# Issuing the plain transposes of a hybrid decoder step in TensorE's transpose mode

### What does this kernel compute?

```python
q, k, v, o, ig, fg, glu_v, glu_g, g_a, g_b = jnp.split(rmsnorm(x, mix_g) @ w_in, IN_SPLITS, axis=-1)
# per head and chunk:
s = jnp.einsum('bhtk,bhsk->bhts', q, k) * jnp.exp(D - m_t[..., None])
num = w_inter[..., None] * jnp.einsum('bhvk,bhtk->bhtv', C, q) + jnp.einsum('bhts,bhsv->bhtv', s, v)
h = num / jnp.maximum(jnp.abs(den), jnp.exp(-m_t))[..., None]
C_new = g_inter[..., None, None] * C + jnp.einsum('bhs,bhsv,bhsk->bhvk', g_s, v, k)
n_new = g_inter[..., None] * n + jnp.einsum('bhs,bhsk->bhk', g_s, k)
hA = (hc * lax.rsqrt(jnp.mean(hc * hc, axis=-1, keepdims=True) + EPS)).reshape(B, T, N_HEADS * DV)
hA = (hA * head_g.astype(f32) * jax.nn.sigmoid(o.astype(f32))).astype(x.dtype)
yA = hA @ w_mo
```

### Which lines change?

The four kinds of transposes are issued with `nc.tensor.transpose` in place of `nc.tensor.matmul`, with the same operands for the first three. For the head outputs the selecting matrix `work_rows` (74 x 96) gives way to the 74 x 74 identity; all 74 rows are turned, and the readers skip the first 4 columns of each block. `work_rows` is no longer loaded, which takes 96 of the columns out of the second packed constant tensor. The transposes with `turn` and `turn_back` (`mT`, `xT`), which reorder rows, and those of the gates stay matmuls.

```diff
-            mm = nc.tensor.matmul
+            mm, turn_over = nc.tensor.matmul, nc.tensor.transpose
...
             for i in range(2):
                 claim(pe, ("kd", i))
                 for b in range(4):
-                    t = mm(of(("kd", i))[0:ND, P * b:P * b + P], kd[:, 4 * i + b, :], ident, start=True, stop=True)
+                    t = turn_over(of(("kd", i))[0:ND, P * b:P * b + P], kd[:, 4 * i + b, :], ident)
                 filled(t, ("kd", i))
...
             claim(pe, "vown")
             for j in range(NBLK):
-                t = mm(of("vown")[:, P * j:P * j + P], vT[:, P * j:P * j + P], ident, start=True, stop=True)
+                t = turn_over(of("vown")[:, P * j:P * j + P], vT[:, P * j:P * j + P], ident)
             filled(t, "vown")
...
                 for j in range(NBLK):
-                    t = mm(of(("kt", c))[:, P * j:P * j + P], kT[:, c, P * j:P * j + P], ident, start=True, stop=True)
+                    t = turn_over(of(("kt", c))[:, P * j:P * j + P], kT[:, c, P * j:P * j + P], ident)
                 filled(t, ("kt", c))
...
             pe.wait_ge(S["hA_ready"], 1)
             for i in range(2):
-                turned(("hT", i), hd, vec2("work_rows"), V)
+                claim(pe, ("hT", i))
+                for b in range(4):
+                    c = P * (4 * i + b)
+                    t = turn_over(of(("hT", i))[:, WN * b:WN * b + V], hd[:, c:c + P], ident[0:V, 0:V])
+                filled(t, ("hT", i))
...
-                    fn(hA_hi[:, b, :], outputs(("hT", i))[:, b % 4, :], ACT.Copy, scale=vec1("head_g")[:, b:b + 1]).then_inc(S["hA_hi_ready"], 1)
+                    fn(hA_hi[:, b, :], outputs(("hT", i), ND)[:, b % 4, :], ACT.Copy, scale=vec1("head_g")[:, b:b + 1]).then_inc(S["hA_hi_ready"], 1)
```

More of the change, by code:

```diff
@@ L86 @@
                      ("tri", P), ("last", P), ("mask", NBLK * WP), ("sel", NBLK * V),
-                     ("sel_dec", V), ("work_rows", WN), ("pair", 2 * NH), ("mask_dec", ND)]:
+                     ("sel_dec", V), ("pair", 2 * NH), ("mask_dec", ND)]:
     PK2[_name] = (_n, _n + _size)
@@ L559, in gate, with turned @@
                 filled(token_rows((kind, i), (kind, 2 * i + 1), hi, lo), (kind, i))
-            def turned(job, x, order, rows=W):
+            def turned(job, x, order):
                 claim(pe, job)
@@ L566, in turned @@
                     c = P * (4 * job[1] + b)
-                    t = mm(of(job)[:, WN * b:WN * b + WN], x[0:rows, c:c + P], order[0:rows, :], start=True, stop=True)
+                    t = mm(of(job)[:, WN * b:WN * b + WN], x[0:W, c:c + P], order[0:W, :], start=True, stop=True)
                 filled(t, job)
@@ L1472, in _ @@
                 for b in range(4 * i, 4 * i + 4):
-                    t = stt(hA_lo[:, b, :], outputs(("hT", i))[:, b % 4, :], vec1("head_g")[:, b:b + 1], hA_hi[:, b, :].bitcast(F32), ALU.mult, ALU.subtract)
+                    t = stt(hA_lo[:, b, :], outputs(("hT", i), ND)[:, b % 4, :], vec1("head_g")[:, b:b + 1], hA_hi[:, b, :].bitcast(F32), ALU.mult, ALU.subtract)
                 emptied(t, ("hT", i))
@@ L1671 @@
     pair[np.arange(4 * NH), np.arange(4 * NH) % (2 * NH)] = 1
-    work_rows = np.zeros((P, WN), f32)
-    work_rows[ND + np.arange(W), np.arange(W)] = 1
     mask_dec = np.zeros((P, ND), f32)
@@ L1709 @@
         parts2 = {"ident": np.eye(P, dtype=f32), "turn": turn, "turn_back": turn_back, "tri": tri, "last": last, "mask": mask,
-                  "sel": sel, "sel_dec": sel_dec, "work_rows": work_rows, "pair": pair, "mask_dec": mask_dec}
+                  "sel": sel, "sel_dec": sel_dec, "pair": pair, "mask_dec": mask_dec}
         C = arr(state_C)[0, c].reshape(NH * DH, DH)[vperm].reshape(NH, DH, DH)
```

### What did one profiled run look like?

The page is one execution under the profiler, slowest core; times in us unless marked ns, Lnnn a source line. Parts: engine busy times, 40 slices in busy tenths (PEclk is TensorE's granted clock), DMA queues, the critical chain, the costliest instruction groups (busy, mean ns, idle before and its releaser), DMA issues.

```text
span 377.8 us, 7569 instructions; the slowest of 8 cores (374.9 to 377.8 us)
## 1 busy us (share of the span) xinstructions
PE 355.0 (94%) x2850; PEld 337.6 (89%) x2850; DVE 231.3 (61%) x422; ACT 157.5 (42%) x228; POOL 66.4 (18%) x70
## 2 busy tenths in 40 slices
PE   2899699989999999999989999989999999999992
PEld 2899699989999997889979999989999999997872
DVE  1212785855264068468689789962456646899953
ACT  2010719361334104377994687622210100444824
POOL 0000068888898100000000000000000000000000
PEclk9999899989999999999999999999999999999997
DMA  6999999960326820017999999998999999999601
GB/s 127 350 320 333 343 317 327 323 233 2 113 79 201 291 101 2 1 16 266 295 272 290 292 322 337 338 343 281 320 343 341 351 325 291 299 289 305 219 0 31
DMA packets 14383, 90.94 MB, mean 241 GB/s; under 512 B 1776, under 2 KB 3184, under 8 KB 4108
## 3 DMA queue, kind: packets, MB, share of 16 engines
q1 hardware_dynamic: 13508, 88.21, 71.6%
q10 hardware_dynamic: 840, 2.25, 2.1%
HBM read 88.65 MB, written 1.81 MB: 239 GB/s over the span
## 4 chain that ended last, share of the span: by engine, by line
PE 70%; DMA 11%; DVE 8%; issue 5%; ACT 4%; SPq 1%; DVEq 0%; ACTq 0%
PE bank L515 25%; DMA xn_sb<-xn 9%; PE bank L544 5%; PE bank L545 4%; PE bank L546 4%; PE bank L737 4%; DVE ring_rest L1350 4%; PE bank L587 3%; PE bank L892 3%; PE bank L890 3%; PE bank L891 3%; PE bank L589 3%; PE bank L588 3%; DMA ring<-w_glu 2%; PE bank L698 2%
## 5 line engine op out<-in xcount | busy, mean ns | idle before, releaser
L1350 DVE TENSOR_TENSOR ring_rest<-ring,hi 128x2048 fp32r<-128x2048 f32 x37 | 83.4, 2287 | 7.4 <-ACT hi L947 5.9
L515 PE MATMUL bank<-uc,ring 128*128 128x96 f32 x640 | 71.7, 275 | 0.0
L515 PEld LDWEIGHTS bank<-uc,ring 128*128 128x128 f32 x640 | 71.5, 192 | 0.0
L947 ACT ACTIVATE hi<-ring 128x2048 fp32r<-128x2048 f32 x26 | 48.7, 1912 | 6.5 <-DMA ring<-w_out 4.4
L587 PE MATMUL bank<-xhi,whi 128*128 128x258 f32 x144 | 42.2, 293 | 0.0
L589 PE MATMUL bank<-xhi,wlo 128*128 128x258 f32 x144 | 41.5, 288 | 0.0
L588 PE MATMUL bank<-xlo,whi 128*128 128x258 f32 x144 | 41.4, 287 | 0.0
L515 PE MATMUL bank<-xog,ring 128*128 128x100 f32 x256 | 32.4, 294 | 4.8 <-DMA ring<-w_glu 4.8
L515 PEld LDWEIGHTS bank<-xog,ring 128*128 128x128 f32 x256 | 32.1, 210 | 5.2 <-issue 5.2
L1607 POOL TENSOR_TENSOR uc<-uc,ctmp 128x330 f32<-128x330 f32 x30 | 32.9, 1097 | 4.3
L1606 POOL TENSOR_TENSOR ctmp<-upad,pk_sb 128x330 f32<-128x330 f32 x30 | 29.3, 976 | 4.6 <-POOL uc L1607 0.5
(11 more groups left out here) (297 smaller groups left out, 688.1 us busy)
## 6 DMA issues: line engine op xcount, KB each, us to landing
ring<-w_up SPq DMA_DIRECT2D x22, 1024.0 KB, 9.6
ring<-w_down SPq DMA_DIRECT2D x11, 1024.0 KB, 7.2
ring<-w_glu SPq DMA_DIRECT2D x7, 1024.0 KB, 19.5
ring<-w_k SPq DMA_DIRECT2D x4, 1024.0 KB, 30.4
ring<-w_q SPq DMA_DIRECT2D x4, 1024.0 KB, 15.9
ring<-w_v SPq DMA_DIRECT2D x4, 1024.0 KB, 5.8
ring<-w_o SPq DMA_DIRECT2D x4, 1024.0 KB, 6.5
ring<-w_ga SPq DMA_DIRECT2D x4, 1024.0 KB, 6.0
```

What stands on the lines that cost most here:

```text
L515: t = mm(out[:, col:col + n], w[:, k, c * P:c * P + P], rhs(panel, k), start=k == 0, stop=k == KB - 1)
L947: fn(place(m)[0][:, :], panel_at(SPLIT[m]), ACT.Copy).then_inc(S["mixw_hi_ready"], 1)
L1350: return tt(dst, x, hi.bitcast(F32), ALU.subtract)
```

### How fast was the old version?

| what | before |
|---|---|
| time, median of 3 | 378.8 us |
| the profiled execution, its own time | 379.33 us |
| span of its slowest core (core 7) | 377.8 us |
| spans of the 8 cores | 374.9 to 377.8 us |
| mean granted clock of the cores | 0.980 to 0.993 |
| TensorE busy (matmuls) | 355.0 us, 94% |
| TensorE busy (weight loads) | 337.6 us, 89% |
| VectorE / ScalarE / GpSimd busy | 231.3 / 157.5 / 66.4 us |
| chain that ended last | TensorE 70%, DMA 11%, VectorE 8%, issue 5%, ScalarE 4% |
| HBM traffic | 239 GB/s over the span |

### Faster or slower?

The kernel needs nearly the same time, 0.35% less.

The changed kernel takes 378.39 us (median of 22 runs, 376.34 to 399.44) beside 380.04 us for the kernel before on the same chips. The ratio of the two is 0.9965, with a 95% interval of 0.9952 to 0.9978: faster by 0.35%, or 1.3 us (0.8 to 1.8); the ratio leaves out executions that were disturbed, such as the one of 399.44 us.

The account below looks back on a forecast made before the run. TensorE was taken to bound the kernel where the change acts, 94% busy. Savings of 0.9 + 1.0 + 0.45 = 2.35 us, less friction, about 2.0 us, gave 376.8 us, range 375.5 to 379.3.

Parts of the forecast that it names:

- One record in place of two: All 28 changed transposes on TensorE: one record of each kind where an fp32 matmul needs two, halving each group.
- Decode keys: Eight transposes of the decode keys, 1.84 us on the chain: 0.9 us saved, reaching the end in full.
- Own values and first own keys: Transposes ahead of the weighted sums: 1.0 us saved, within 1.1 us of room before VectorE's last scores limit it.
- Second own keys: Four transposes behind the weighted sums: nothing gained, since TensorE waits for a weight panel until 168.13 us anyway.
- Head outputs: Head-output transposes, 1.76 us: 0.9 us saved, half counted (0.45), since loads, ScalarE and VectorE set the panels behind.
- Friction between the modes: Switches between matmul and transpose mode on TensorE: some loss, taking the sum from 2.35 to about 2.0 us.
- strongest way to the other side: TensorE records don't halve, transposes overlap less, each costing 0.27 us: 24 add about 1.0 us, 379.8 us; slower: chance 0.07.

### Why the prediction's mechanism held and its sum was made of wrong parts

**The main cause.** In transpose mode an fp32 transpose is one weight load and one matmul record where the matmul with the identity is two of each. This takes 3.7 us off TensorE in 28 transposes (1.0 decode keys, 1.5 own values and keys, 1.2 head outputs), and 2.0 us off the way from the first decode-key transpose to ScalarE's last scaling of the output y, called the stretch here: 244.6 us before on the median core, 242.65 after, and 244.6 again in a kernel that kept all else of the change and had only the transposes back as matmuls. Of the 1.5 us of own values and keys about 1.0 is lost again in waits of TensorE for VectorE and ScalarE, of the 1.2 us of the head outputs about 0.8. The time fell by 0.35% (0.22 to 0.48%) in one comparison and by 0.59% (0.39 to 0.79%) in another.

**One record in place of two: right.** The prediction inferred it from the 16 records that eight transposes left; after, there are 8.

**Decode keys, forecast to give 0.9 us in full: right, a little low.** Counted from the start of the decode-key transposes, the scores start 0.9 us sooner (1.8 to 0.9). With only the own values and keys back as matmuls, the weighted sums started at 11.3 us where the kernel before had 12.4, so 1.1 us sooner: 0.97 us from the group itself, and 0.1 us since the first head's scores behind it take 1.83 us in place of 1.93.

**Own values and first own keys, forecast to give 1.0 us: mis-sized, and this is the step that failed.** The weighted sums behind them also need VectorE's scores of the last head. The prediction compared the moment these are ready (140.92 us) with the start of the weighted sums in the chain (142.02) and took the 1.1 us between as room. TensorE's timeline has that start at 141.86 us, and TensorE starts 0.46 to 0.50 us after VectorE's last instruction: in the kernel after it stands idle for 0.36 to 0.40 us of that, on every core. So 141.86 - 140.92 - 0.50 = 0.44 us was there to be had. With the own values and both groups of own keys put back as matmuls the stretch grew by 0.45 us.

**Second own keys, forecast to give nothing: right.** Their 0.5 us are visible at the start of the values stage (2.0 us gained) and gone at the gates (1.5): in between TensorE waits for a weight panel that ScalarE rounds and VectorE subtracts.

**Head outputs, forecast to give half of 0.9 us: the size was right, by luck.** TensorE saved 1.2 us, not 0.9, since with 74 columns a record is also shorter. Of that 0.45 us reached the end, as the kernel with only the head outputs as matmuls shows (243.1 us against 242.65), and half of 0.9 was a guess. The prediction named loads, ScalarE and VectorE together. The runs narrow it. ScalarE had waited only 0.27 us for the first head outputs; now its sigmoid of the last gate holds it, so it comes to the rounding of the next weight panel 0.48 us sooner and no more. From that panel to the output projection VectorE runs back to back. Having that panel rounded and subtracted ahead of the head outputs moved the start of the mLSTM output by 0.7 us and the end by nothing; a kernel in which VectorE reached the addition of the branches 1.8 us later, held up by subtractions that GpSimd had been given, ended 1.75 us later.

**Friction between the modes, 0.35 us: none shows.** The prediction took it from no row. The parts as measured are 1.1 + 0.45 + 0 + 0.45 = 2.0 us, which is the whole of the stretch. The forecast of 2.0 us was met by luck: a term too large by 0.55 us was set off by a friction that no run shows and by a decode-key term that was 0.2 us too small.

**From the stretch to the time.** This is the other step that missed. The prediction subtracted 2.0 us from the median of three runs, 378.8 us. With 22 runs the kernel before was at 380.04, so 378.39 lies 1.6 us above the predicted 376.8, though in its range, and the fall was 1.3 us (0.8 to 1.8) where 2.0 was forecast; in the second comparison, on another chip, the kernels took 379.07 and 376.74. The time is that of the slowest of eight cores, and the cores come to the decode keys between 124.2 and 130.6 us, whatever the kernel, from part of the work that the change doesn't touch; the mean span of a core of the changed kernel was 374.5 us in the first comparison and 373.1 in the second, with the same stretch. The first comparison's interval ends at 0.48%, just short of the 0.53% that 2.0 us are; the second's spans it. Whether the first fell short by that spread or by cores disturbed further on (core 0 of its profiled execution lost its whole gain to waits for weight panels, 244.7 us) stays open.

The **strongest way to the other side**, transposes that don't overlap, didn't happen: a single one with 128 columns lasts 0.27 us as before, but they follow each other at 0.11 to 0.13 us.

The Trainium skill, "TensorE: Matmul & The Clock Gate", section "Terms", calls the mode four times faster for FP32. The trace shows 2.1 times for the decode keys (1.84 to 0.87 us) and 3.5 times for the head outputs (1.76 to 0.51); the measurement decides.

### What carries over to other kernels?

Plain fp32 transposes on TensorE belong in transpose mode: half the records for the same operands. But price each group at its place: a transpose that fills time until another engine is ready gives only what is left once the hand-over (0.46 to 0.50 us from VectorE's end to TensorE's start here) is taken from the room. Read that room from the engine's own timeline, since the chain's pieces don't overlap and moved the start by 0.16 us here. And where the time is the slowest of several cores, judge a 2 us change by a stretch that starts at the change, core by core: it repeated within 0.1 us on five or more of the eight cores, where the time needed 22 runs. Before work is moved to an idle engine, look whether the two engines can run that work side by side: here GpSimd's 2 x 2.3 us of subtraction held VectorE up for longer than the 2 x 1.1 us that they spared it.

### What did the runs show of the hardware?

- With 128 columns a transpose costs 0.11 to 0.13 us in a row (eight decode-key blocks in 0.87 us, four of the own values in 0.50), with 74 columns 0.064 (eight in 0.51). As matmuls both cost 0.22 to 0.25. The median weight load of own values, own keys and head outputs falls from 192 to 140 ns. That of the decode keys, with 4 columns in place of 128, is 87 ns as a matmul and 85 in transpose mode, and their group halves all the same.
- VectorE and GpSimd take turns in subtractions of two SBUF operands. With GpSimd given two half panels, VectorE's next full panel (128 x 2048, 2.3 us alone) ended 2.14 to 2.15 us behind GpSimd's end on all eight cores, whether VectorE's own record lasted 2.91 or 4.50 us. The Trainium skill, "GPSIMD Engine Reference", section "1. Specifications", lists their SBUF interfaces as shared, with contention for VectorE instructions that have two SBUF inputs, and the trace agrees with these numbers.
- Part of the cores' spread ahead of the decode keys is the granted clock. In the kernel after, core 7 had 0.71 from 80 to 88 us and reached the decode keys at 130.6 us, core 3 had 1.00 and reached them at 125.3 us. Over all eight cores of this execution the order is the same: the three with 1.00 in both windows from 72 to 88 us arrive at 125.2 to 125.8 us, three with 0.87 to 0.92 at 127.6 to 127.9, core 0 with 0.80 and 0.78 at 128.4, core 7 last. It is only a part: in the kernel before the four cores with 1.00 in both windows arrived at 126.4 to 127.9 us. The windows 72:80 and 80:88 us of core 7, then of core 3, then 72:80 of core 0 (length, busy time of TensorE, its weight loads, VectorE, ScalarE and GpSimd, clock, DMA share, GB/s):

```profile
72.00:80.00 8.00, 5.15 (x37) 4.97 (x35) 6.37 (x10) 5.97 (x9) 6.79 (x7) 0.86 0.96 318
80.00:88.00 8.00, 8.00 (x52) 7.95 (x53) 1.46 (x5) 1.79 (x3) 7.00 (x8) 0.71 0.24 96
```

```profile
72.00:80.00 8.00, 8.00 (x71) 7.95 (x70) 6.69 (x9) 7.00 (x10) 6.81 (x7) 1.00 0.97 330
80.00:88.00 8.00, 8.00 (x68) 7.47 (x68) 3.82 (x6) 2.48 (x5) 7.00 (x8) 1.00 0.18 70
```

```profile
72.00:80.00 8.00, 7.89 (x57) 7.66 (x56) 6.64 (x10) 7.25 (x10) 6.81 (x7) 0.80 0.94 304
```

Core 7's TensorE was busy for only 5.15 us of the window in which its clock fell, core 3's for all 8. But core 0's was busy for 7.89 us of that window and its clock fell too, so the busy time of these 8 us doesn't tell the cores apart, and what made it fall stays open. A clock of 0.71 is a mean of a part at 1.2 GHz and a part at 2.4; in that window core 7 passed 52 matmul records where core 3 passed 68.
